# Routed experts' rows: weighted on chip and added by the scatter, in place of stored pairs summed later

### What is the reference?

```python
def _routed_experts(xf, idx, w, w_gate, w_up, w_down):
    ...
    def block_fn(args):
        toks, e = args
        xb = xf[toks]
        return _swiglu(xb, w_gate[e], w_up[e], w_down[e])

    yb = lax.map(block_fn, (row_tok.reshape(n_blocks, EXPERT_BLOCK), block_e))
    return jax.ops.segment_sum(yb.reshape(R, D) * row_w[:, None], row_tok, num_segments=N)

def _moe(u, router_w, router_bias, w_gate, w_up, w_down, sh_gate, sh_up, sh_down):
    B, T, D = u.shape
    xf = u.reshape(B * T, D)
    idx, w = _route(xf, router_w, router_bias)
    routed = _routed_experts(xf, idx, w, w_gate, w_up, w_down)
    return (routed.astype(u.dtype) + _swiglu(xf, sh_gate, sh_up, sh_down)).reshape(B, T, D)
```

### Which lines change?

Weights are stored beside the tokens: a row of `u_d` has 512 + 64 numbers, the last 64 the token's weight for each expert, and the gather brings them along. DVE copies the expert's column to `slot_w`; ScalarE multiplies by it when it moves the result out of PSUM. The scatter goes to `sum_d` with one row for each half token, and adds. Since two adding scatters must not overlap, each waits until the one before has landed. The sums are cleared early in the kernel. `combine` loads one array and does one multiply by the gate. The matrices and steps that ordered the pairs are gone.

```diff
-        u_d = scratch("u_d", [TOK * 2, 512])[:, :]
-        pair_d = scratch("pair_d", [TOK * TOPK * 2, 512])[:, :]
+        u_d = scratch("u_d", [TOK * 2, ROW])[:, :]
+        sum_d = [scratch(f"sum_d{l}", [TOK * 2, 512])[:, :] for l in range(2)]
...
+            for l in range(2):
+                whole = sum_d[l].rearrange("(p a) n -> p (a n)", a=5)
+                for half in range(2):
+                    pool.dma_start(whole[:, half * 1280:(half + 1) * 1280], qz_all[:, 0:1280])\
+                        .then_inc(sem("sums_cleared"), 16)
...
-            def scatter(s, stored):
+            def scatter(l, s, stored):
                 pool.sem_inc(sem("pool_passed"), 1)
                 pool.indirect_dma_start(
-                    out=pair_d, out_offset=bass.IndirectOffsetOnAxis(ap=yi[:, s:s + 1], axis=0),
+                    out=sum_d[l], out_offset=bass.IndirectOffsetOnAxis(ap=yi[:, s:s + 1], axis=0),
                     in_=y_sb[:, s, :], in_offset=None,
-                    bounds_check=2 * TOK * TOPK - 1, oob_is_err=False).then_inc(stored, 16)
+                    bounds_check=2 * TOK - 1, oob_is_err=False, compute_op=ALU.add).then_inc(stored, 16)
...
                     if not first:
                         pool.wait_ge(sem("yi_ready"), e + base)
-                        scatter((s + 2) % 3, sem(f"y_stored{(s + 2) % 3}"))
+                        if not (isinstance(e, int) and e == 1):
+                            prior = (s + 1) % 3
+                            pool.wait_ge(sem(f"y_stored{prior}"), (i + (stored_l[prior] + s // 2)) * 16)
+                        scatter(l, (s + 2) % 3, sem(f"y_stored{(s + 2) % 3}"))
...
-                wait(act, "selT_full", l + 1)
-                act.copy(selT, psum[6][0:NE, 0:TOK]).then_inc(signal("selT_ready"), 1)
+                wait(act, "weights_ready", l + 1)
+                for t, (t0, r) in enumerate(TILES):
+                    for half in range(2):
+                        act.dma_start(dram(u_d, (2 * t0 + half) * ROW + 512, [[2 * ROW, r], [1, NE]]), wgt[0:r, t, :])\
+                           .then_inc(sem("weights_stored"), 16)
...
-                    act.copy(y_sb[:, s, :], psum[3 + s][:, :]).then_inc(sem("y_ready"), 1)
+                    act.activation(y_sb[:, s, :], psum[3 + s][:, :], ACT.Copy, scale=slot_w[:, s:s + 1])\
+                       .then_inc(sem("y_ready"), 1)
...
+                    tt(hs[:, s, :], sil[:, s, :], psum[s][:, P:2 * P], ALU.mult).then_inc(sem("h_ready"), 1)
+                    dve.tensor_copy(slot_w[:, s:s + 1], xg[:, s, ds(e + 512, 1)])
                     if fetch:
                         rows_wanted(e + 3, s)
-                    tt(hs[:, s, :], sil[:, s, :], psum[s][:, P:2 * P], ALU.mult).then_inc(sem("h_ready"), 1)
...
-            def load_pairs(l):
...
+            def load_sums(l):
+
+                act.wait_ge(sem("sums_stored"), l + 1)
+                for t, (t0, r) in enumerate(TILES):
+                    act.dma_start(y_sum[0:r, t, :], sum_d[l][2 * t0:2 * (t0 + r), :].rearrange("(p a) n -> p (a n)", a=2))\
+                       .then_inc(sem(f"sums_loaded{t}"), 16)
...
             def combine(l, mod=None):
...
-                            pair, w = y_pairs[n][0:r, j, 0:COMB_DVE], w8[0:r, t, 4 * half + j:4 * half + j + 1]
...
-                    lin.wait_freed(dve, job)
+                    dve.wait_ge(sem(f"sums_loaded{t}"), 16 * (l + 1))
+                    run.run(stt(u[0:r, t, :], side(mgate, t), 1.0, y_sum[0:r, t, :], ALU.add, ALU.mult))
                     run.run(tt(x[0:r, t, :], x[0:r, t, :], u[0:r, t, :], ALU.add))
```

More of the change, by code:

```diff
@@ L18 @@
 TOK = SEQ + DB * DT
-COMB_DVE = 384
+ROW = 512 + 64
 SHARED_FROM = 7
@@ L238, in hybrid_trunk_step @@
         upto = sb("upto", [P, P])
-        before = sb("before", [P, P])
         upto64 = sb("upto64", [P, P])
@@ L248, in hybrid_trunk_step @@
         tri8 = sb("tri8", [P, 8, 8])
-        pair0 = sb("pair0", [NE, TOK])
-        nth = sb("nth", [P, TOPK])
+        code = sb("code", [NE, TOK])
         half_id = sb("half_id", [P, 1])
@@ L264, in hybrid_trunk_step @@
         alrT = sb("alrT", [RANK, TOK])
-        w8 = sb("w8", [P, 3, TOPK])
+        slot_w = sb("slot_w", [P, 3])
         ov_idx = sb("ov_idx", [1, OVER_LIST], I32)
@@ L318, in hybrid_trunk_step @@
         moe_end = cursor[0]
-        xg = carve(3 * 512, 3, 512)
+        xg = carve(3 * ROW, 3, ROW)
         xT = carve(3 * 512, 3, 512)
@@ L349, in hybrid_trunk_step @@
         cursor[0] = moe_end
[L350 to L354, removed]
+        y_sum = carve(3 * D, 3, D)
         cursor[0] = 0
@@ L403, in sample_ada @@
             return int(1 <= b <= ADA_IN_SAMPLE - 2)
[L405 to L408, removed]
+        moe_pe = ["router_full", "selT_full", "counts_full"] + ["sh_gu_full", "sh_turned", "sh_down_full"] * 3 + ["over_turned"]
+        moe_act = ["sigmoid_ready"] + ["sh_silu", "sh_hT_ready", "sh_out"] * 3
+        moe_dve = ["chosen", "weights_ready", "tab2_ready", "index_ready", "over_ready", "counted"]
+        moe_dve += ["sh_hidden"] * 3 + ["over_listed", "over_placed"]
         fox_pe, fox_act, fox_dve = ["table_full"] * 4, [], ["table_ready", "kn_ready"]
@@ L456, in hybrid_trunk_step @@
         plan_jobs += [("gla_wo", j, t) for t in range(3) for j in range(2)]
-        plan_jobs += [("comb", 0, t) for t in range(3)]
         plan_jobs += [("kv", j, t) for (j, t), _ in KV_SLOTS] + [("w_q", h) for h in range(FH)]
         plan_jobs += [("fox_wo", j, t) for t in range(3) for j in range(2)]
-        plan_jobs += [("comb", 1, t) for t in range(3)]
         lin = BankRing(sem, "lin", [0, 1, 5], plan_jobs,
@@ L511, in plan @@
             moe(0)
+            wr.at(3)
+            wr.take(("over",), 3, (sem("sums_stored"), 1), loads=0)
             wr.at(0)
-            for n in range(2, 6):
-                by_pe = (sem("pairs_half"), n // 2 + 1) if n % 2 == 0 else last_use(lin, ("comb", 0, n // 2))
-                wr.take(("pairs", n), 2, [(sem("pairs_used"), n + 1), by_pe], loads=0)
             for j in range(4):
@@ L749, in _ @@
                 in_offset=bass.IndirectOffsetOnAxis(ap=page_col[:, 0:1], axis=0)).then_inc(sem("lf_loaded"), 16)
-            for m in (upto, before, upto64, after64, upto8, after8, ones, group64, group8):
+            for m in (upto, upto64, after64, upto8, after8, ones, group64, group8):
                 run.do(pool.memset(m[:, :], 1.0))
@@ L760, in _ @@
             triangle(upto[:, :], ALU.is_ge, 0, [[1, P]], -1)
-            triangle(before[:, :], ALU.is_ge, -1, [[1, P]], -1)
             for m, w in ((after64, 64), (upto64, 64), (after8, 8), (upto8, 8)):
@@ L785, in _ @@
             run.settle()
-            run.do(pool.tensor_copy(pair0[:, :], pair0[:, :].bitcast(I32)))
-            run.do(pool.tensor_copy(nth[:, :], nth[:, :].bitcast(I32)))
+            run.do(pool.tensor_copy(code[:, :], code[:, :].bitcast(I32)))
             run.do(pool.tensor_copy(ov_code[:, :], ov_code[:, :].bitcast(I32)))
@@ L829, in experts, with one @@
                     pool.wait_ge(sem(f"u_stored{t}"), 16 * (l + 1))
-                def one(e, s, first=False, last=False):
+                pool.wait_ge(sem("weights_stored"), 16 * 6 * (l + 1))
+                pool.wait_ge(sem("sums_cleared"), 16 * 4)
+                stored_l = [Y_STORED[l - 1][s] if l else 0 for s in range(3)]
+                def one(e, s, i, first=False, last=False):
                     if not last:
@@ L843, in experts @@
                 for e in range(3):
-                    one(e, e, first=(e == 0))
+                    one(e, e, 0, first=(e == 0))
                 with pool.Fori(1, 20) as i:
                     for s in range(3):
-                        one(i * 3 + s, s)
+                        one(i * 3 + s, s, i)
                 for e in range(60, 64):
-                    one(e, e % 3, last=(e >= 61))
+                    one(e, e % 3, e // 3, last=(e >= 61))
                     if e == 62:
@@ L855, in experts @@
                 pool.wait_ge(sem("yi_ready"), base + NE)
-                scatter(0, sem("y_stored0"))
+                pool.wait_ge(sem("y_stored2"), 16 * Y_STORED[l][2])
+                scatter(l, 0, sem("y_stored0"))
             def gather_over(l, j):
@@ L864, in gather_over @@
                     pool.tensor_copy(xi[:, 1:2], xidx[:, ds(col, 1)]).then_inc(done, 1)
-                    pool.tensor_copy(yi[:, 1:2], yidx[:, ds(col, 1)]).then_inc(done, 1)
+                    pool.tensor_copy(yi[:, 1:2], xidx[:, ds(col, 1)]).then_inc(done, 1)
                     pool.wait_ge(done, j * 2 + 2)
@@ L881, in body @@
                     pool.indirect_dma_start(
-                        out=pair_d, out_offset=bass.IndirectOffsetOnAxis(ap=yi[:, 1:2], axis=0),
+                        out=sum_d[l], out_offset=bass.IndirectOffsetOnAxis(ap=yi[:, 1:2], axis=0),
                         in_=y_sb[:, 1, :], in_offset=None,
```

(98 more changed lines are left out.)

10 lines of the change are left out of this document (2 added, 8 removed).

### What does the profiler show before the change?

One profiled execution on the slowest core, in us unless ns is written; L12 is line 12 of the kernel. 1 busy time (PEld: TensorE's weight loads), 2 busy tenths in 40 slices (PEclk: granted clock), 3 DMA queues, 4 the chain that ended last, 5 costly groups with the idle time before them and its releaser, 6 DMA issues. The chain is left out here.

```text
span 2061.4 us, 33965 instructions
## 1 busy us (share of the span) xinstructions
PE 1673.2 (81%) x13033; PEld 1022.7 (50%) x13034; DVE 686.2 (33%) x1821; ACT 310.8 (15%) x665; POOL 354.5 (17%) x453
## 2 busy tenths in 40 slices
PE   5997988597788887775699998887687899887775
PEld 3455654354455554443355677664344455544432
DVE  0211235611413331221612265646412333331126
ACT  0121211111101111000001244331011011110110
POOL 3000100122212222221000222100122222222220
PEclk8998999699999999998789999998799999999997
DMA  9378882799999999994923599995599999999966
GB/s 330 145 289 324 312 333 97 300 421 422 424 383 388 417 420 407 402 393 161 361 67 139 186 289 341 317 352 217 211 424 424 409 420 404 422 418 410 409 261 229
DMA packets 132059, 674.12 MB, mean 327 GB/s; under 512 B 28111, under 2 KB 40527, under 8 KB 91620
## 3 DMA queue, kind: packets, MB, share of 16 engines
q1 hardware_dynamic: 84880, 570.20, 70.2%
q10 hardware_dynamic: 21604, 55.96, 8.1%
q0 software_dynamic: 25456, 46.27, 6.2%
HBM read 651.03 MB, written 46.94 MB: 339 GB/s over the span
## 5 line engine op out<-in xcount | busy, mean ns | idle before, releaser
L2346 PE MATMUL bank<-ring,work 128*64 128x256 f32 x4128 | 485.9, 388 | 109.7 <-DMA ring<-in_exp_w 107.2
L2346 PEld LDWEIGHTS bank<-ring,work 128*64 128x64 f32 x4128 | 328.3, 140 | 304.2 <-issue 120.3
L2358 PE MATMUL bank<-ring,work 128*64 128x512 f32 x1032 | 251.6, 605 | 63.6 <-DVE work L1782 60.4
L813 POOL DMA_INDIRECT work<-u_d,work x128 | 129.4, 1011 | 773.4 <-DVE work L1750 425.3
L2074 PE MATMUL bank<-ring,uT 128*128 128x512 f32 (+1 forms) x896 | 255.9, 501 | 6.7 <-DVE u L1499 4.2
L1750 DVE COPY work<-work 128x1 int32<-128x1 int32 (+1 forms) x128 | 19.3, 153 | 658.1 <-ACT work L1198 657.4
L2074 PEld LDWEIGHTS bank<-ring,uT 128*128 128x128 f32 (+1 forms) x896 | 118.5, 168 | 135.0 <-issue 113.8
L820 POOL DMA_INDIRECT pair_d<-work x128 | 133.1, 1040 | 114.2 <-issue 75.5
L2358 PEld LDWEIGHTS bank<-ring,work 128*64 128x64 f32 x1032 | 73.9, 136 | 151.4 <-issue 146.6
L1192 ACT COPY work<-bank 128x512 f32<-128x512 f32 x128 | 75.0, 586 | 368.0 <-PE bank L2358 367.9
L1198 ACT ACTIVATE work<-bank 128x128 f32<-128x128 f32 x128 | 35.5, 277 | 532.7 <-PE bank L2346 532.7
(11 more groups left out here) (361 smaller groups left out, 1696.9 us busy)
## 6 DMA issues: line engine op xcount, KB each, us to landing
ring<-in_exp_w SPq DMA_DIRECT2D x128, 2048.0 KB, 21.3
ring<-in_exp_w SPq DMA_DIRECT2D x128, 1024.0 KB, 20.8
ring<-in_ada_w SPq DMA_DIRECT2D x24, 2048.0 KB, 11.7
ring<-in_cache_k SPq DMA_DIRECT2D x128, 256.0 KB, 6.8
ring<-in_cache_v SPq DMA_DIRECT2D x128, 256.0 KB, 7.3
ring<-in_gla_w_in SPq DMA_DIRECT2D x6, 2048.0 KB, 17.0
ring<-in_kv_w_mod SPq DMA_DIRECT2D x4, 2048.0 KB, 11.8
work<-pair_d ACTq DMA_DIRECT2D x4, 2048.0 KB, 9.6
```

Of the source, the lines that this page charges most:

```text
L813: pool.indirect_dma_start(out=xg[:, s, :], out_offset=None, in_=u_d, in_offset=bass.IndirectOffsetOnAxis(ap=xi[:, s:s + 1], axis=0), bound ...
L2346: ins = mm(psum[s][64 * c:64 * c + 64, 0:2 * P].rearrange("p (a n) -> p a n", a=2), xT[:, s, j * P + 64 * half:j * P + 64 * half + 64], gu ...
L2358: ins = mm(psum[3 + s][64 * c:64 * c + 64, :], hT[:, s, 64 * f:64 * f + 64], w[:, f, c * 512:(c + 1) * 512], start=(f == 0), stop=(f == 1) ...
```

### How fast was the old version?

| | |
|---|---|
| median of 3 runs | 2058.04 us |
| span of the profiled execution | 2061.4 us |
| PE busy | 1673.2 us (81%) |
| DVE busy | 686.2 us (33%) |
| ACT busy | 310.8 us (15%) |
| POOL busy | 354.5 us (17%) |
| moved by DMA | 674.12 MB, mean 327 GB/s |
| queue of the weights (q1) | 570.20 MB, 70.2% of 16 engines |
| queue of gathers and scatters (q0) | 46.27 MB, 6.2% of 16 engines |
| chain that ended last, largest part | DMA of expert weights, 17% |

### What did the forecast say?

The prediction took transfers to bound the kernel where the change acts longest. From 2058 us it took 50 us for the layers' ends and added 40 us for destination reads and gathered weights: 2048 us, range 1998 to 2130.

### Did it help?

Slower: a run takes 6.4% more time than it did.

The changed kernel takes 2186.51 us (median of 4 runs, 2183.9 to 2198.19) against 2054.49 us before (median of 4): ratio 1.064, interval 1.0604 to 1.0676. It is slower by 132 us; 2048 us had been forecast, with a range of 1998 to 2130 us.

A forecast was written before the change was run, and what follows sets the result against it.

The forecast's parts named there:

- The ends of the layers: After each layer's last scatter: one sum loaded, no weighted additions; 24 us saved in the second layer, about 26 in the first.
- The loop is bound by transfers: Expert loops: DMA engines 0.96 busy at 394 GB/s in the second layer, the first looking the same.
- The price of the addition: Scatters also read their destination, 21 MB, 53 us in full; with 7 us for gathered weights, 40 us charged.
- the ride: Gathers in the expert loops: 64 weights brought along with each row, 2.6 MB, 7 us.
- the discount: Expert loops: 40 us charged for destination reads (53) and gathered weights (7), since not all falls where DMA limits.
- The wait: Expert loops: each scatter waits for the one before to land; no term in the sum, named only as a risk.
- the strongest way to the other side: Expert loops: landings staying 9.4 us against a period of 8.4 cost 128 us in all, time about 2140 us.
- The argument against it: Expert loops: much of the 9.4 us landing is queueing behind gather and weights, which a later scatter would largely escape.

### Why was the prediction wrong?

**The cause.** The change lengthens both expert loops, by 175 us together, and shortens the two ends of the layers by 52 us (profiled executions). The runs divide the 175 us: with three arrays of sums a layer (one for each slot, so that no wait is needed), plain scatters and no waits the loops take 1089.9 us against 1079.1 us before; a narrow gather brings them back to 1080.0 us, so the wider gather is 10 us. Letting those scatters add gives 1167.8 us: the addition is 78 us. The changed kernel, with one array and its waits, has 1254.5 us: the wait, on top of the addition, is 87 us. In measured times the addition without waits moved 2042 to 2121 us, and the wait moved 2121 to 2216 us with the same three arrays. The main cause of the loss is thus a chain: each adding scatter is issued only when the one before has landed, 9.7 us after its issue (median, second loop), and an expert takes 9.96 us where it took 8.56. The traces show the limit changing place: in the second loop TensorE waited 48.3 us for weights and not for gathers before, and 105.8 us for gathers and not for weights after.

**The ends of the layers: right in kind, and the total partly by luck.** I forecast 24 us saved after the second layer and 26 us after the first, from one loaded array in place of 10.5 MB of pairs and one product in place of eight weighted additions. The trace gives 22.2 us after the second layer. From the first layer's last scatter to the last normalising step behind its `combine` it gives 21.2 us (52.56 to 31.33). Another 8.6 us were gained between there and the second loop, for which I had counted nothing, and they bring the total to 52 us beside the 50 forecast.

**The loop is bound by transfers: right before the change,** and so what a scatter takes from the DMA engines comes back in the loop: with the addition and no waits, 63 us more of all 16 engines' time and 78 us more of loop. With the waits it is the chain that binds. The run with plain scatters to three arrays and a narrow gather shows the other side: with the loop's transfers as before, the loops take 1080.0 us against 1079.1, although ScalarE scales each result and DVE copies a column for each expert.

**The price of the addition: less than half of what it measured.** I priced the reading of the destination at the mean bandwidth, 53 us in full, added 7 us for the weights that ride along, and then charged 40 of these 60 us because "not all falls where DMA is the limit". It falls wholly there: the addition measured 78 us in the loops and the ride 10 us, 88 together. The bandwidth itself was nearly the right price for engine time: a plain row of 2 KB held an engine 81 ns, which on 16 engines is 404 GB/s, and the addition 99 ns more, 63 us in all where I had 53. So of the 48 us missing, 20 are the discount, 10 the engine time, 3 the ride, and 15 are loop time beyond the engine time, for which no run shows a reason. With the full 53 + 7 us the sum would have been 2068 us, still far from 2186 us.

**The wait: counted as nothing, and half of the loss.** The sum had no term for it; it stood as the strongest way to the other side, at 2140 us, which even my range (to 2130) left out. That rival had the mechanism, a landing longer than the period, but no price for the addition in it. The argument against it was that a serial scatter would queue less, and land sooner than 9.4 us. For plain scatters that is true: with the wait alone in the kernel before, landings fell from 9.2 to 7.9 us and the cost was 17 us. For adding ones it is not enough: they land in 9.7 us after one another, longer than the 8.56 us of an expert. Divided by the 126 steps between the experts' scatters (63 a layer; the overflow block's time is within), the changed kernel's loops take 9.96 us an expert, the period before was 8.56 us. The step that failed was to judge the wait by the plain scatter's landing, and the addition by its bytes, each by itself: the addition lengthens just the latency that the wait puts in a row. Waits with plain scatters, in the kernel before, cost 17 us; additions without waits, on three arrays, 79 us; both together on three arrays 174 us (2216.2 against 2042.2). The first loop alone, before any left-out sum can change the routing, says the same: 562.5 us plain without waits, 572.3 plain with waits (one array), 602.6 adding without waits, 644.3 adding with waits. A sum of separate terms cannot show this joint cost.

That the price is the chain's and not the waits' own was shown by leaving two of three waits out, on three arrays: 2121.01 us, the same as with none at 2121.19 us. That it isn't a conflict of additions in the same rows was shown by three arrays with all waits: 2216 us.

The Trainium skill (DMA: Bandwidth & Descriptors, Rules for kernel authors) says that an accumulating DMA reads its destination and writes it later with nothing holding the bytes in between, so that one must wait for the earlier DMA's semaphore; that is why the wait belongs to the addition on one array. No run here adds on one array without the wait, so none shows what would be lost. The same page of the Trainium skill (Queues, rings and completion order) says that an engine goes round its queues a packet at a time. The landings here fit with that, 9.7 us with all weights and 7.8 us with a third of them left out, but do not show the turns themselves.

**What stays open.** How the 87 us of the wait divide between the chain of landings itself, the gathers that come late behind it in GpSimd's queue (TensorE waited 105.8 us for them in the second loop), ScalarE's waits for its buffers, and the granted clock, which fell from 0.95 to 0.86 in the first loop with three arrays and waits. Also what the 7.8 us are that a landing keeps when a third of the weights is left out, and what the addition costs beyond the engines' time (78 us of loop, 63 us of engines). No complete version of the adding scatter came under the time before; the best took 2121 us.

### What carries over to other kernels?

Before stores are turned into adding DMAs on one array, compare two numbers: the landing of one such DMA in a serial chain, measured with the adding form (9.7 us here, 7.9 us for the plain one), and the period of the loop (8.56 us). Even a plain landing of 7.9 us under that period cost 17 us. Price the addition by its own packets (here 99 ns more for a 2 KB row), and charge it in full where transfers bind the loop; here even that came 15 us short of what the loops showed. Arrays enough that successive additions may overlap take the chain away; they do not take the addition's transfer time away, while work moved out of a layer's end pays once a layer.

### What was not expected of the hardware?

- An adding row of 2048 B is a packet of its own, 180 ns; plain, two rows share a packet of 4096 B, 162 ns. GpSimd's issue of the DMA took 1.60 us instead of 1.03 us, and 1.59 us with half rows.
- Landings of 11.5 us that overlap (three arrays, no waits) cost less than landings of 9.7 us one after another: 2121 against 2216 us.
- With the same plain scatters, storing only half of each row took the first loop from 562.5 to 541.8 us. A loop bound by the loads of weights is sensitive to its small stores too.
- At the same busy share of the DMA engines, 0.98, the second loop moved 377 GB/s with the addition and 404 GB/s without: the counted bytes per second fall, the busy share does not.
